# Weight loads issued one 512 KB slot at a time, and issued for two slots at once

### Which function is being tuned?

```python
# first block: attention with forget gates, then a gated FFN with a causal convolution of three taps
q, k, v, f_logit = jnp.split(h @ w_in, [hd, 2 * hd, 3 * hd], axis=-1)   # w_in: 2048 x (3 * 2048 + 16)
h = h + attention(q, k, v, f_logit) @ w_out                             # 2048 x 2048
up = rms_norm(h, ...) @ w_up                                            # 2048 x 11264
gate, val = jnp.split(conv(up), 2, axis=-1)
h = h + (jax.nn.silu(gate) * val) @ w_down                              # 5632 x 2048
# second block: HGRN2 and banded attention, gated and merged, then a squared-ReLU FFN
z = rms_norm_2(h, ...) @ w_in_2                                         # 2048 x 11264
merged = gate_a * (y_a @ w_branch_a) + gate_b * (y_b @ w_branch_b)      # each 1024 x 2048
h = h + merged @ w_out_2                                                # 2048 x 2048
h = h + jnp.square(jax.nn.relu(rms_norm_2(h, ...) @ w_up_2)) @ w_down_2  # 2048 x 8192, 8192 x 2048
return rms_norm_2(h, norm_final_w_2)
```

### Which lines change?

From FFN1 on (round R3), one DMA of 1 MB loads two neighbouring slots of the ring, an even one and the odd one behind it. It is issued once VectorE has split both slots that it overwrites, so it waits for a value of `w_lo_ready` that is one higher than that of the even slot's load before. Its landing is signalled on the even place's semaphore alone, and ScalarE waits on that one for both slots. A pair of the down projections is the four row tiles of one iteration in one chunk of columns. The stages up to the first attention's output projection keep loads of 512 KB.

```diff
--- before.py
+++ after.py
@@ -394,6 +394,14 @@
         def _(sp):
             x = a["x"].rearrange("b (t p) d -> p (b t) d", p=P)
 
+            def load_two(R, p, w, row, col):
+
+                ring = p % RING
+                sp.wait_ge(w_lo_ready, RING * R + p - AHEAD + 1)
+                src = w[row:row + 2 * SLOT_K * P, bass.ds(col, CW)].rearrange("(k p) n -> p k n", p=P)
+                sp.dma_start(raw[:, ring:ring + 2, :].rearrange("p r (k n) -> p (r k) n", k=SLOT_K),
+                             src).then_inc(landed[ring], 16)
+
             def load(R, p, w, row, col, wait=True):
                 ring = p % RING
                 if wait:
@@ -439,17 +447,17 @@
 
             def ups1(R, i):
                 for k in range(2):
-                    for s in range(SPC):
-                        load(R, k * SPC + s, a["up1"], s * SLOT_K * P, i * CW + k * D_FF)
+                    for s in range(0, SPC, 2):
+                        load_two(R, k * SPC + s, a["up1"], s * SLOT_K * P, i * CW + k * D_FF)
 
             def downs(R, p0, w, i):
                 for n in range(NCH):
-                    for s in range(JT // SLOT_K):
-                        rows = w[bass.ds(i * CW + s * SLOT_K * P, SLOT_K * P), n * CW:(n + 1) * CW]
-                        p = p0 + n * (JT // SLOT_K) + s
-                        sp.wait_ge(w_lo_ready, RING * R + p - AHEAD)
-                        sp.dma_start(raw[:, p % RING, :].rearrange("p (k n) -> p k n", k=SLOT_K),
-                                     rows.rearrange("(k p) n -> p k n", p=P)).then_inc(landed[p % RING], 16)
+                    rows = w[bass.ds(i * CW, CW), n * CW:(n + 1) * CW]
+                    p = p0 + 2 * n
+                    ring = p % RING
+                    sp.wait_ge(w_lo_ready, RING * R + p - AHEAD + 1)
+                    sp.dma_start(raw[:, ring:ring + 2, :].rearrange("p r (k n) -> p (r k) n", k=SLOT_K),
+                                 rows.rearrange("(k p) n -> p k n", p=P)).then_inc(landed[ring], 16)
 
             ups1(R3, 0)
             with sp.Fori(1, FFN1) as i:
@@ -458,19 +466,19 @@
                 downs(R, 2 * SPC, a["down1"], i - 1)
             downs(R4 - 2, 0, a["down1"], FFN1 - 1)
             for c, col in enumerate(Z2_COL):
-                for s in range(SPC):
-                    load(R4, c * SPC + s, a["w2"], s * SLOT_K * P, col)
+                for s in range(0, SPC, 2):
+                    load_two(R4, c * SPC + s, a["w2"], s * SLOT_K * P, col)
             for n in range(NCH):
-                for s in range(SPC):
+                for s in range(0, SPC, 2):
                     w, r = (a["wa"], s) if s < SPC // 2 else (a["wb"], s - SPC // 2)
-                    load(R5, n * SPC + s, w, r * SLOT_K * P, n * CW)
+                    load_two(R5, n * SPC + s, w, r * SLOT_K * P, n * CW)
             for n in range(NCH):
-                for s in range(SPC):
-                    load(R6, n * SPC + s, a["wo2"], s * SLOT_K * P, n * CW)
+                for s in range(0, SPC, 2):
+                    load_two(R6, n * SPC + s, a["wo2"], s * SLOT_K * P, n * CW)
 
             def ups2(R, i):
-                for s in range(SPC):
-                    load(R, s, a["up2"], s * SLOT_K * P, i * CW)
+                for s in range(0, SPC, 2):
+                    load_two(R, s, a["up2"], s * SLOT_K * P, i * CW)
 
             ups2(R7, 0)
             with sp.Fori(1, FFN2) as i:
@@ -960,10 +968,14 @@
         def _(act):
             chain = Chain(act, act_self)
 
-            def split(R, p):
+            def split(R, p, single=False):
 
                 q = p + AHEAD
-                act.wait_ge(landed[q % RING], 16 * (R + q // RING + 1))
+                paired = not single if not isinstance(R, int) else R + q // RING >= R3
+                if paired and q % 2:
+                    act.wait_ge(landed[q % RING - 1], 16 * (R + q // RING + 1))
+                else:
+                    act.wait_ge(landed[q % RING], 16 * (R + q // RING + 1))
                 if not (isinstance(R, int) and R + q // RING == 0):
                     act.wait_ge(slot_done, RING * R + p)
                 act.activation(w_hi[:, q % RING, :], raw[:, q % RING, :], ACT.Copy).then_inc(w_hi_ready, 1)
@@ -1158,7 +1170,7 @@
 
             def fox_pass(R, g, first=False):
                 for p in range(3 * SPC):
-                    split(R, p)
+                    split(R, p, single=True)
                     if first:
                         first_steps(p)
                     else:
```

### What did one profiled run look like?

One profiled execution on the slowest core, in us unless ns is written; L12 is line 12 of the kernel. 1 busy time (PEld: TensorE's weight loads), 2 busy tenths in 40 slices (PEclk: granted clock), 3 DMA queues, 4 the chain that ended last, 5 costly groups with the idle time before them and its releaser, 6 DMA issues.

```text
span 2412.1 us, 33869 instructions
## 1 busy us (share of the span) xinstructions
PE 2395.5 (99%) x12100; PEld 2085.8 (86%) x12100; DVE 1642.0 (68%) x1842; ACT 1287.7 (53%) x1710; POOL 212.6 (9%) x360
## 2 busy tenths in 40 slices
PE   9999999999999999999999999999999999999998
PEld 8888888888888888888888888888888888888887
DVE  6666665777777777786978655566666666666666
ACT  6555555655555555564444555555544444444444
POOL 0111111100000000000010100001010000000000
PEclk9999999999999999999999999999999999999999
DMA  8877767887877788757666866677887877777775
GB/s 255 266 213 230 220 215 237 251 238 235 237 236 234 234 235 235 231 184 221 213 203 213 242 207 197 182 233 252 241 234 219 236 226 232 226 222 234 221 237 175
DMA packets 270396, 545.87 MB, mean 226 GB/s; under 512 B 22011, under 2 KB 23395, under 8 KB 270179
## 3 DMA queue, kind: packets, MB, share of 16 engines
q1 hardware_dynamic: 244064, 469.82, 64.0%
q0 software_dynamic: 22192, 70.28, 10.4%
q10 hardware_dynamic: 4051, 4.59, 0.6%
HBM read 508.93 MB, written 35.68 MB: 226 GB/s over the span
## 4 chain that ended last, share of the span: by engine, by line
PE 71%; issue 14%; DMA 11%; DVE 2%; POOL 1%; ACT 1%; ACTq 0%; POOLq 0%; DVEq 0%
PE acc L505 22%; PE acc L506 22%; PE acc L507 22%; DMA scratch<-up_rows 6%; DMA up_rows<-scratch 4%; POOL scratch L2213 1%; DVE w_lo L1512 1%; PE acc L555 1%; PE acc L665 0%; PE acc L647 0%; ACT w_hi L969 0%; DMA raw<-in_w 0%; PE acc L811 0%; PE acc L518 0%; PE acc L680 0%
## 5 line engine op out<-in xcount | busy, mean ns | idle before, releaser
L1512 DVE TENSOR_TENSOR w_lo<-raw,w_hi 128x1024 fp32r<-128x1024 f32 x887 | 1077.4, 1221 | 644.8 <-ACT w_hi L969 639.0
L969 ACT ACTIVATE w_hi<-raw 128x1024 fp32r<-128x1024 f32 x887 | 934.3, 1056 | 898.1 <-PE acc L507 745.0
L505 PE MATMUL acc<-w_hi,A_hi 128*128 128x512 f32 x1912 | 732.7, 383 | 0.0
L506 PE MATMUL acc<-w_lo,A_hi 128*128 128x512 f32 x1912 | 724.6, 379 | 0.0
L507 PE MATMUL acc<-w_hi,A_lo 128*128 128x512 f32 x1912 | 724.6, 379 | 0.0
L505 PEld LDWEIGHTS acc<-w_hi,A_hi 128*128 128x128 f32 x1912 | 361.4, 189 | 52.3 <-issue 0.7
L507 PEld LDWEIGHTS acc<-w_hi,A_lo 128*128 128x128 f32 x1912 | 361.4, 189 | 51.3
L506 PEld LDWEIGHTS acc<-w_lo,A_hi 128*128 128x128 f32 x1912 | 361.5, 189 | 49.6
L505 PE MATMUL acc<-w_hi,B_hi 128*128 128x512 f32 x800 | 304.6, 381 | 1.4 <-DVE w_lo L1512 1.4
L505 PE MATMUL acc<-w_hi,C_hi 128*128 128x512 f32 x800 | 303.5, 379 | 0.0
L506 PE MATMUL acc<-w_lo,B_hi 128*128 128x512 f32 x800 | 303.2, 379 | 0.0
(11 more groups left out here) (217 smaller groups left out, 1277.2 us busy)
## 6 DMA issues: line engine op xcount, KB each, us to landing
raw<-in_up SPq DMA_DIRECT2D x304, 512.0 KB, 4.5
raw<-in_w SPq DMA_DIRECT2D x271, 512.0 KB, 4.6
raw<-in_down SPq DMA_DIRECT2D x216, 512.0 KB, 4.9
raw<-in_wo SPq DMA_DIRECT2D x64, 512.0 KB, 5.3
turn_rows<-scratch POOLq DMA_DIRECT2D x23, 512.0 KB, 3.2
scratch<-turn_rows POOLq DMA_DIRECT2D x92, 128.0 KB, 6.2
up_rows<-scratch POOLq DMA_DIRECT2D x21, 512.0 KB, 4.9
scratch<-up_rows POOLq DMA_DIRECT2D x84, 128.0 KB, 5.3
```

What stands on the lines that cost most here:

```text
L505: pe.matmul(o, hi[:, kt, ts], wh, start=first and kk == 0, stop=False)
L506: pe.matmul(o, hi[:, kt, ts], wl, start=False, stop=False)
L969: act.activation(w_hi[:, q % RING, :], raw[:, q % RING, :], ACT.Copy).then_inc(w_hi_ready, 1)
L1512: dve.tensor_tensor(w_lo[:, q % RING, :], raw[:, q % RING, :], f32(w_hi[:, q % RING, :]), ALU.subtract).then_inc(w_lo_ready, 1)
```

### How fast was the old version?

| | |
|---|---|
| device time, median of 3 | 2412.17 us (2411.63 to 2412.43) |
| the profiled execution, its own time | 2413.92 us |
| its span | 2412.1 us |
| TensorE (PE) busy | 2395.5 us, 99% |
| VectorE (DVE) busy | 1642.0 us, 68% |
| ScalarE (ACT) busy | 1287.7 us, 53% |
| granted TensorE clock | 0.999 of full speed |
| split on DVE (L1512), 887 times | mean 1221 ns |
| split on ACT (L969), 887 times | mean 1056 ns |
| addition of a chunk to the residual on DVE (L1559), 114 times | mean 1216 ns |

### What happened to the run time?

Slower: a run takes 3.4% more time than it did.

The changed kernel takes 2495.64 us, the median of four executions (2486.39 to 2501.59); the kernel before takes 2412.3 us beside it. The ratio is 1.0339, with a 95% interval of 1.0327 to 1.0352: 83 us slower. The profiled execution of the changed kernel took 2486.39 us (span 2484.6 us), and the trace accounts for that one.

A forecast was written before the change was run, and what follows sets the result against it. TensorE was taken to bound the kernel, leaving the weight ring's slack to decide. FFN2's 42 us, a similar loss per FFN1 iteration and little in the projections, partly absorbed, gave a 43 us loss: 2455 us, range 2411 to 2530.

The forecast's parts named there:

- The mechanism: Weight ring: half is refilled at a time, with 10.36 us for its whole cycle of landing plus 3.62 us.
- TensorE bounds the kernel, and the slack of the weight ring is what counts: Where the change acts: TensorE busy 200.00 of 200 us, so only few stalls to gain and ring slack to lose.
- A pair fits only if it lands within 5.4 us, and it lands in about 6.0: FFN2's weight ring: a pair must land within 5.4 us; estimated landing 5.3 to 6.3 us, likeliest 6.0.
- The formula: One FFN2 iteration: four landings plus 20.0 us of engine work must fit in 16 slots, 41.4 us.
- 1.7 from the queue's average rate: Weight-load queue: another 512 KB adds 1.7 us to a landing, at about 304 GB/s.
- FFN2 loses 42 us: FFN2: each iteration loses about 2.6 us, 42 us over 16 iterations.
- the engine terms: FFN2's ring: 3.62 us of splits and signals per cycle, plus VectorE's other work; 20.0 us per iteration.
- FFN1 loses a similar amount per iteration, partly absorbed: FFN1: 11 iterations, loading VectorE more heavily, each lose an amount similar to FFN2's 2.6 us, partly absorbed.
- Three slots of split weights absorb some of it: TensorE's side: the three slots of split weights it holds absorb some loss, leaving 43 us likeliest.
- The projections lose little: Projections: little loss expected, no size given.
- The other side: Weight ring: pairs land in 5.3 us, the ring never binds, fewer issues and rarer collisions leave 2410 us; faster 0.05.

The follow-up runs named there:

- the late issue alone: Changed kernel with two 512 KB loads per pair, both issued once both old slots are split, each signalling its own slot's landing: 2443.9 us, ratio 1.0129.
- the common signal alone: Changed kernel with two 512 KB loads per pair, issued as early as before, neither slot split until both have landed: 2439.88 us, ratio 1.0112.

### Why was the prediction right in its direction and wrong in its split?

The prediction was 2455 us, in a range of 2411 to 2530, and slower with a chance of 0.70. Measured were 2495.6 us against 2412.3, a loss of 83 us where 43 was put likeliest. The mechanism held, and the parts of the sum did not: FFN2's term was over three times too high, FFN1's was too low, and an absorption was taken off that no trace shows. That the time lies well inside the range is in part the luck of errors that go opposite ways.

**The main cause.** Half of the ring of weight slots is now refilled and released at a time, so a load's landing, two splits and the engines' other work add up to one serial cycle. It takes 11.06 us in FFN1 and 10.56 us in FFN2, and TensorE needs 10.36 us for the four slots that it works on meanwhile. The ring sets the time: ScalarE's waits for landings went from 144.5 to 884.6 us. Two runs show it from both sides. With the changed kernel's waits and signals all kept, but half the bytes per load, the landing fell to 3.65 us and the kernel took 2409.8 us, all of the loss gone. And with two loads of the old size per pair, still issued only when both old slots were split and split only when both had landed, it took 2534.7 us. With the late issue alone it took 2443.9 us and with the common signal alone 2439.9 us, about 30 us lost each; together they close the cycle.

**TensorE bounds the kernel, and the slack of the weight ring is what counts: right.** The kernel before kept TensorE busy for 200.00 of 200 us in FFN2, and ScalarE had 745 us of waits for TensorE in hand. The changed kernel has 191.9 us of those, and its TensorE is busy for 197.28 of the same 200 us.

**A pair fits only if it lands within 5.4 us, and it lands in about 6.0: right in substance.** The formula was four landings and 20.0 us of engine work per FFN2 iteration. With the measured mean of 5.67 us it gives 42.7 us; the trace has four cycles of 10.56, 42.2 us, against TensorE's 41.4. The mean has to be used for this: the page's median, 5.3 us, would have said that the ring fits. The mean is made of two kinds: pairs that met no packet of GpSimd's DMA queue landed in 5.17 us in FFN2, the others in 6.77 us. The fastest landings went from 3.5 to 4.9 us, 1.4 us for the second 512 KB, where the prediction took 1.7 from the queue's average rate. The Trainium skill (DMA: Bandwidth & Descriptors, Anatomy of one DMA — SWDGE (gpsimd) path) gives about 2 us plus bytes over 436 GB/s for DMAs that GpSimd issues, from which 1.2 us more may be estimated; SyncE's loads here, at 1.4 us, are near it.

**FFN2 loses 42 us: wrong, it lost 11.1 us.** That is over 14.5 of its 16 iterations, 0.8 us each where 2.6 was forecast. The landing was put at 6.0 us and was 5.67 us. Four times 0.33 us is 1.3 us per iteration, half of the 2.6 us. Another 0.4 us is in the engine terms, 4.9 us per cycle measured against 5.0. A cycle that lies only 0.20 us above TensorE's 10.36 is that sensitive.

**FFN1 loses a similar amount per iteration, partly absorbed, and its sum was never written out: the step that failed most.** It lost 38.2 us over 9.7 of its 11 iterations, 4.0 us each, five times FFN2's 0.8. An iteration of FFN1 has 24 slots, six cycles and not four, and each is 0.70 us too long and not 0.20. Of these 0.50 us more, 0.30 us is the landing (5.97 us in the mean; 55 of 108 pairs met packets of GpSimd's queue, in FFN2 35 of 112) and 0.18 us the two engines' other work.

**Three slots of split weights absorb some of it: not seen.** The prediction's terms were 42 us for FFN2 and, at 2.6 us for 11 iterations, 29 us for FFN1; the total of 43 us needs 28 us of them absorbed. Measured over 58 cycles in each stage, the excess of the cycle makes 40.6 and 11.6 us, and the stages lost 38.2 and 11.1 us. So at most 3 us were absorbed.

What stands inside FFN1's cycle is seen in one of them; issues by SyncE, splits on ScalarE, then VectorE.

```profile
697.25 0.37 SPq L402 DMA_DIRECT2D raw<-in_up  x1
...
707.58 0.37 SPq L402 DMA_DIRECT2D raw<-in_up  x1
```

```profile
702.29 1.06 ACT L981 ACTIVATE w_hi<-raw 128x1024 fp32r<-128x1024 f32 x1 [3.51 <-DMA raw<-in_up]
703.96 1.07 ACT L1252 ACTIVATE C_hi<-scratch 128x1024 fp32r<-128x1024 f32 x1 [0.60 <-DVE scratch L1797]
704.93 1.04 ACT L981 ACTIVATE w_hi<-raw 128x1024 fp32r<-128x1024 f32 x1
...
703.78 1.22 DVE L1524 TENSOR_TENSOR w_lo<-raw,w_hi 128x1024 fp32r<-128x1024 f32 x1
705.06 1.23 DVE L1803 TENSOR_TENSOR C_lo<-scratch,C_hi 128x1024 fp32r<-128x1024 f32 x1
706.20 1.22 DVE L1524 TENSOR_TENSOR w_lo<-raw,w_hi 128x1024 fp32r<-128x1024 f32 x1
```

The load is issued at 697.25 and ScalarE starts at 702.29, once it has landed. Between the even and the odd split ScalarE converts C_hi and VectorE computes C_lo, and the next load can go out at 707.58 only, 10.33 us after the first, although this landing took just 5.0 us. In the mean ScalarE needs 2.72 us where two splits are 2.11, and VectorE 2.09 us after it where one split is 1.22: 1.5 us of other work and waits in every cycle, against 1.3 us in FFN2. With three quarters of VectorE's two later convolution taps left out, FFN1's loss fell from 38.2 to 17.9 us at the same landing, and the kernel took 2469.8 us; with the same taps left out of the kernel before, it took 2409.5 us.

**The projections lose little: wrong.** Between the FFNs 17.2 us were lost. By the starts of ScalarE's splits, the input projection lost some 7 us of it, the branch projections 6 and the output projection 3. The branch and output projections are as dense in slots as the FFNs; their cycles were 10.90 and 10.80 us, with landings of 5.66 and 6.28 us.

**A cost that the prediction didn't have.** In the changed kernel TensorE's granted clock fell to half for 3.4 us five times between 481 and 1400 us, each time within 0.6 us of the end of an idle time of TensorE of 2.2 to 4.2 us; the kernel before shows no such stretch before its last 7 us. That is 17 us at half speed, at most 8.5 us of the loss. The other executions, 3 to 15 us longer than the profiled one, report mean granted clocks of 0.993 to 0.996 against 0.995; 0.002 less over 2500 us is about 10 us more at half clock, 5 us of time, so such stretches can explain only part of the 15 us, and the rest stays open.

**The other side.** It was put as landings of 5.3 us, which would leave 2410 us. The run with half the bytes took 2409.8 us, but its landings were 3.65 and 3.97 us: the way was right, a landing of 5.3 us itself was not run, and the changed kernel's 5.67 and 5.97 us didn't meet the condition.

### What carries over to other kernels?

Before loads of a ring are merged, write down the cycle of the places that are refilled together: mean landing, plus every instruction that stands, in program order, between the landing and the last release, on each engine. It must fit in the consumer's time for the whole ring, in each stage by itself, and the mean and not the median landing goes into it. A larger transfer can take fewer microseconds of the queue (1461 against 1544 us here) and still slow the kernel; where a pair was filled by two loads, keeping either the early issue or a signal for each brought the loss from 122 to about 30 us, and keeping both is the kernel before. A deeper ring was not run. The mean landing also depends on what else moves: here on GpSimd's transfers, by the trace.

### What did the runs show of the hardware?

Two 512 KB loads issued back to back in place of one of 1 MB took 6.22 us in FFN2 until both had landed, against 5.67 us; the second was issued 0.56 us behind the first. In the kernel as a whole that was 39 us (2534.7 against 2495.6 us), of which a lower granted clock may hold up to 17. The Trainium skill (Perfetto Trace Analysis, DMA Optimizations) says both that larger DMAs use the bandwidth better and that smaller ones may let work start sooner; this case has the first in the queue's 58.8% of the span against 64.0%, and the second in the 83 us.

In FFN1 of the changed kernel no load of 1 MB took longer than 5.25 us when no packet of GpSimd's DMA queue started meanwhile; with such packets the mean was 6.86 us. In the kernel before it was 4.22 against 5.67 us for 512 KB. That GpSimd's packets cause the later landings is the near reading, and no run shows it.

In some places a short stall came just ahead of a lowered clock. The changed kernel in FFN1, around 480 us: VectorE, then TensorE, then the windows' row of that stretch (busy us by engine, granted clock, DMA share, GB/s).

```profile
477.08 1.23 DVE L1524 TENSOR_TENSOR w_lo<-raw,w_hi 128x1024 fp32r<-128x1024 f32 x1 [2.56 <-ACT w_hi L981]
478.22 1.66 DVE L1772 SCALAR_TENSOR_TENSOR scratch<-scratch,conv 128x255 f32<-128x255 f32 x4
479.92 1.22 DVE L1571 TENSOR_TENSOR resid<-resid,acc 128x1024 f32<-128x1024 f32 x1
...
478.57 0.38 PE L515 MATMUL acc<-w_hi,C_lo 128*128 128x512 f32 x1
481.27 0.78 PE L513 MATMUL acc<-w_hi,C_hi 128*128 128x512 f32 x1 [2.32 <-DVE resid L1571]
481.84 0.63 PE L514 MATMUL acc<-w_lo,C_hi 128*128 128x512 f32 x1
...
481.30:484.70 3.40, 3.40 (x8) 2.77 (x9) 3.05 (x6) 1.59 (x2) 0.00 (x0) 0.50 0.55 124
```

VectorE waited 2.56 us for ScalarE's split; its taps and the addition that frees a PSUM bank stood behind it, and TensorE sat idle for 2.32 us until 481.27. From then the granted clock is 0.50, the level of 1.2 GHz, for 3.4 us, and the matmul of 0.38 us takes 0.63 to 0.78 us. The Trainium skill (TensorE: Matmul & The Clock Gate, What's actually happening) says that it is recent activity of TensorE that releases the full clock; this stretch agrees. All five such stretches begin within 0.6 us of the end of an idle time of TensorE, of 2.17, 2.32, 2.47, 2.75 and 4.16 us; five others of 2.02 to 3.05 us in the same trace left the clock at full speed, so the length of one stall doesn't decide it alone. In the run with two early loads and a common signal an idle time of 1.86 us came just ahead of such a stretch.
